# Building the state's phase table on GpSimd instead of VectorE, beside the third feed-forward

### What does this kernel compute?

```python
lam_bar = jnp.exp(lam * dt)                     # 32 groups x 64 complex states
b_bar = ((lam_bar - 1.0) / lam)[..., None] * b_c
bu = jnp.einsum('gpc,bsgc->sbgp', b_bar, u)
_, states = lax.associative_scan(combine, (a, bu), axis=0)   # state = lam_bar * state + bu
y = jnp.einsum('gcp,sbgp->bsgc', c_c, states).real + d_skip * u
```

### What was edited?

The six wide and five narrow instructions of each doubling move from the DVE generator to a new function, `StateTables.gpsimd`, which POOL runs in the block of the third feed-forward: 48 wide and 35 narrow instructions, each waiting for the one before. POOL starts when a new semaphore (`s5_unit_made`) says that DVE has made the cosine and sine of one step, scaled to unit length; DVE does this earlier in its list than before. The temporary columns of POOL lie in another row of `rowbuf`; the wide temporary stays in `work`. The last instruction of the angle doubling, a product with 2, becomes a sum.

What is left on DVE is cut in 16 pieces instead of 20, with the long ones split: the first has 7 instructions instead of 25. ACT takes its two sines after the third triple instead of the second. Two semaphores' names are shared between two kinds of stages to make room for the new ones.

```diff
@@ split_ffn_stage
-                if aside is not None and t.n == 1:
+                if aside is not None and t.n == 2:
                     aside.scalar(act)
...
             norm.gpsimd(pool)
+            if aside is not None:
+                aside.gpsimd(pool)
@@ StateTables.vector
         for n in range(9, 0, -1):
+            if n in (9, 5, 1):
+                yield
             mul(dt, dt, a)
             link(V.tensor_scalar(dt, dt, 1.0 / n, 1.0, ALU.mult, ALU.add))
-        yield
...
         for n in range(9, 1, -1):
+            if n in (7, 3):
+                yield
...
+        pr, pi_ = self.phases
+        link(V.memset(pr[:, :, 0:1], 1.0))
+        link(V.memset(pi_[:, :, 0:1], 0.0))
+        mul(t1, cs, cs)
+        mul(t2, sn, sn)
+        add(t1, t1, t2)
+        yield
+        link(V.tensor_scalar(t1, t1, -0.5, 1.5, ALU.mult, ALU.add))
+        mul(turn_re, cs, t1)
+        V.tensor_tensor(turn_im, sn, t1, ALU.mult).then_inc(self.unit.sem, 1)
...
-        n = 1
-        while n < T:
...
+    def gpsimd(self, pool):
...
+        def link(ins):
+            self.made += 1
+            ins.then_inc(self.steps.sem, 1)
+            pool.wait_ge(self.steps.sem, self.steps.base + self.made)
...
+        t1, t2, cs, sn = (c.rowbuf[:, 1, NT * n:NT * n + NT] for n in range(4))
+        pr, pi_ = self.phases
+        pool.wait_ge(self.unit.sem, self.unit.base + 1)
+        turn = [self.column(17), self.column(18)]
         n = 1
         while n < T:
...
+            mul(pr[:, :, new], pr[:, :, 0:n], wide(turn[0]))
+            mul(tmp, pi_[:, :, 0:n], wide(turn[1]))
             sub(pr[:, :, new], pr[:, :, new], tmp)
+            mul(pi_[:, :, new], pi_[:, :, 0:n], wide(turn[0]))
+            mul(tmp, pr[:, :, 0:n], wide(turn[1]))
             add(pi_[:, :, new], pi_[:, :, new], tmp)
             n *= 2
+            if n < T:
+                mul(t1, turn[0], turn[1])
+                mul(t2, turn[1], turn[1])
+                mul(cs, turn[0], turn[0])
+                sub(cs, cs, t2)
+                add(sn, t1, t1)
+                turn = [cs, sn]
```

More of the change, by code:

```diff
@@ L112, in ffn_stage @@
     gate_made, up_made, silu_made, weighed, hidden_made, hidden_used, summed = signals(
-        c, "gate_made", "up_made", "silu_made", "weighed", "hidden_made", "hidden_used", "summed")
+        c, "s_gate_summed", "s_up_summed", "silu_made", "weighed", "hidden_made", "hidden_used", "summed")
     steps = experts * G
@@ L510, in vector @@
             yield
+    def gpsimd(self, pool):
+        pass
     def advance(self):
@@ L1469, in __init__ @@
         self.c_re, self.c_im, self.decay, self.phases, self.readout = c_re, c_im, decay, phases, readout
-        self.reduced, self.sines = signals(c, "s5_angle_reduced", "s5_sines")
+        self.reduced, self.sines, self.unit, self.steps = signals(c, "s5_angle_reduced", "s5_sines", "s5_unit_made", "s5_phase_steps")
         self.column = lambda n: c.rowbuf[:, 0, NT * n:NT * n + NT]
@@ L1483, in vector @@
             self.lam_re, self.lam_im, self.log_dt, self.c_re, self.c_im, self.decay, self.phases, self.readout)
-        dt, a, theta, k, half, sh, sn, m, cs, cm1, nr, ni, inv, cr, ci, t1, t2 = (self.column(n) for n in range(17))
+        dt, a, theta, k, half, sh, sn, m, cs, cm1, nr, ni, inv, cr, ci, t1, t2, turn_re, turn_im = (
+            self.column(n) for n in range(19))
         two_pi = 2 * np.pi
@@ L1568, in vector, with gpsimd @@
                                     op0=ALU.mult, op1=ALU.subtract))
+        yield
         link(V.tensor_scalar(readout[:, 1, :], readout[:, 0, :], -1.0, None, ALU.mult))
[L1570 to L1579, removed]
+    def gpsimd(self, pool):
+        c, G = self.c, self.c.nc.gpsimd
+        self.made = 0
+        def link(ins):
+            self.made += 1
+            ins.then_inc(self.steps.sem, 1)
+            pool.wait_ge(self.steps.sem, self.steps.base + self.made)
+        mul = lambda o, x, y: link(G.tensor_tensor(o, x, y, ALU.mult))
+        add = lambda o, x, y: link(G.tensor_tensor(o, x, y, ALU.add))
+        sub = lambda o, x, y: link(G.tensor_tensor(o, x, y, ALU.subtract))
+        t1, t2, cs, sn = (c.rowbuf[:, 1, NT * n:NT * n + NT] for n in range(4))
+        pr, pi_ = self.phases
+        pool.wait_ge(self.unit.sem, self.unit.base + 1)
+        turn = [self.column(17), self.column(18)]
@@ L1580, in vector @@
         n = 1
         while n < T:
-            wide = lambda s: s.unsqueeze(2).to_broadcast([P, NT, n])
+            wide = lambda m: m.unsqueeze(2).to_broadcast([P, NT, n])
             tmp = c.work[:, 2 * D:2 * D + NT * n].rearrange("p (a k) -> p a k", a=NT)
             new = slice(n, 2 * n)
[L1585 to L1590, removed]
@@ L1591, in vector @@
-            sub(pr[:, :, new], pr[:, :, new], tmp)
[L1592 to L1599, removed]
+            mul(pr[:, :, new], pr[:, :, 0:n], wide(turn[0]))
+            mul(tmp, pi_[:, :, 0:n], wide(turn[1]))
+            sub(pr[:, :, new], pr[:, :, new], tmp)
+            mul(pi_[:, :, new], pi_[:, :, 0:n], wide(turn[0]))
@@ L1614, in advance @@
         self.sines.advance(1)
+        self.unit.advance(1)
+        self.steps.advance(self.made)
 UN, ZN, AN, BN = 0, 2, 4, 8
@@ L3504, in end_stage @@
     stored.advance(64)
-SIGNALS = ("stat_ready root_ready normed packed unloaded gains_loaded ffn_loaded0 ffn_loaded1 gate_made up_made "
+SIGNALS = ("stat_ready root_ready normed packed unloaded gains_loaded ffn_loaded0 ffn_loaded1 "
            "silu_made weighed hidden_made hidden_used summed first_loaded stored vector_chain scalar_chain "
```

3 lines of the change are left out of this document (2 added, 1 removed).

### What did one profiled run look like?

One profiled execution on the slowest core, in us unless ns is written; L12 is line 12 of the kernel. 1 busy time (PEld: TensorE's weight loads), 2 busy tenths in 40 slices (PEclk: granted clock), 3 DMA queues, 4 the chain that ended last, 5 costly groups with the idle time before them and its releaser, 6 DMA issues. The chain is left out here.

```text
span 3235.4 us, 46031 instructions
## 1 busy us (share of the span) xinstructions
PE 3078.5 (95%) x18426; PEld 2696.3 (83%) x18426; DVE 2413.7 (75%) x2718; ACT 1797.4 (56%) x2123; POOL 189.6 (6%) x101
## 2 busy tenths in 40 slices
PE   7998999998899899999999999998999999999997
PEld 6887788876688899899788989997888888888886
DVE  6656666898766666675766666757989989989998
ACT  4445444433244455454444554545777777777776
POOL 0001000002300001110000021100000000000000
PEclk9998999999999999999999999998999999999999
DMA  5552355543155533344554333437999999999995
GB/s 196 184 194 95 120 193 199 181 157 116 65 191 187 191 142 131 135 160 153 186 191 169 139 123 138 166 131 282 359 354 353 355 353 353 358 353 358 353 357 218
DMA packets 97704, 698.66 MB, mean 216 GB/s; under 512 B 10992, under 2 KB 11504, under 8 KB 14064
## 3 DMA queue, kind: packets, MB, share of 16 engines
q1 hardware_dynamic: 97520, 696.11, 58.3%
HBM read 693.97 MB, written 1.05 MB: 215 GB/s over the span
## 5 line engine op out<-in xcount | busy, mean ns | idle before, releaser
L879 PE MATMUL ps<-weight_high,act_parts 128*128 128x512 f32 (+2 forms) x2656 | 748.3, 364 | 11.4 <-DVE weight_low L3059 3.3
L879 PEld LDWEIGHTS ps<-weight_high,act_parts 128*128 128x128 f32 x2656 | 478.3, 190 | 91.4 <-issue 8.0
L879 PE MATMUL ps<-weight_low,act_parts 128*128 128x512 f32 (+2 forms) x1456 | 514.4, 353 | 0.0
L850 PE MATMUL ps<-act_parts,weight_high 128*128 128x512 f32 x1760 | 459.1, 396 | 8.8 <-DVE weight_low L705 8.5
L658 ACT ACTIVATE weight_high<-ring 128x2048 fp32r<-128x2048 f32 x108 | 206.6, 1914 | 310.9 <-PE ps L850 232.3
L850 PEld LDWEIGHTS ps<-act_parts,weight_high 128*128 128x128 f32 x1760 | 319.0, 190 | 69.7 <-DVE weight_low L705 11.3
L879 PE MATMUL ps<-act_parts,weight_low 128*128 128x256 f32 x1312 | 374.3, 285 | 0.0
L705 DVE TENSOR_TENSOR weight_low<-ring,weight_high 128x2048 fp32r<-128x2048 f32 x108 | 247.3, 2291 | 126.8 <-ACT weight_high L658 126.8
L879 PE MATMUL ps<-act_parts,weight_high 128*128 128x256 f32 x1792 | 331.8, 288 | 2.9 <-DVE weight_low L2555 2.9
L2555 DVE TENSOR_TENSOR weight_low<-ring,weight_high 128x2048 fp32r<-128x2048 f32 x82 | 196.1, 2396 | 158.6 <-PE ps L879 143.6
L879 PEld LDWEIGHTS ps<-weight_low,act_parts 128*128 128x128 f32 x1456 | 277.5, 191 | 35.6 <-issue 1.0
(11 more groups left out here) (445 smaller groups left out, 5718.7 us busy)
## 6 DMA issues: line engine op xcount, KB each, us to landing
ring<-in_l_moe_up SPq DMA_DIRECT2D x110, 1024.0 KB, 5.1
ring_more<-in_l_moe_down SPq DMA_DIRECT2D x110, 1024.0 KB, 4.9
ring<-in_l_w_in SPq DMA_DIRECT2D x92, 1024.0 KB, 4.8
vtm<-in_l_moe_gate SPq DMA_DIRECT2D x55, 1024.0 KB, 5.2
merged<-in_l_moe_gate SPq DMA_DIRECT2D x55, 1024.0 KB, 5.0
ring<-in_l_ffn_down SPq DMA_DIRECT2D x52, 1024.0 KB, 4.8
ring<-in_l_ffn_up SPq DMA_DIRECT2D x35, 1024.0 KB, 4.8
ring_more<-in_l_ffn_gate SPq DMA_DIRECT2D x32, 1024.0 KB, 4.8
```

The lines of the kernel that those rows point to most:

```text
L850: return c.nc.tensor.matmul(c.ps[:, bank, :], still, c.act[:, k, :, :].rearrange("p s t -> p (s t)"), start=k == 0, stop=k == KD - 1, skip ...
L879: ins = nc.tensor.matmul(out, still[a], moving[b], start=first and n == 0, stop=last and n == 2, skip_group_check=True)
```

### How long did it take before?

| what | us |
|---|---|
| median of three runs | 3237.45 |
| span of the profiled execution, first to last instruction | 3235.4 |
| PE busy in the span | 3078.5 (95%) |
| DVE busy in the span | 2413.7 (75%) |
| ACT busy in the span | 1797.4 (56%) |
| POOL busy in the span | 189.6 (6%) |

### What did the forecast say?

PE was busy 95% of the span; tables cost 17.62 us. Chain start 655.9 + 67.0 + conflict 35.2 = 758.1, odd mixer at 762.4: 3235.4 + 4.3 = 3239.7 span, plus 2.05 gives 3241.8 us; range 3226 to 3254.

### Faster or slower?

New time over old: 1.0023, so close to no change.

The changed kernel takes 3246.08 us (median of 9 runs), the kernel before 3238.93 in the same series (9 runs). The ratio is 1.0023, with an interval of 1.0014 to 1.0033: slower by 7 us, at the border of the 0.2% that counts as no change here. The profiled span is 3242.1 us against 3235.4, 6.7 us more. The forecast was 3241.8, 4.3 us more than before.

A forecast was written before the change was run, and what follows sets the result against it.

The forecast's parts named there:

- DVE's side alone: Third feed-forward: shorter DVE pieces fit PE's gaps and give back all 17.62 us; next stage would begin at 740.5.
- POOL's chain alone: Third feed-forward: 83 chained POOL instructions take 67.0 us (61 to 85) from 655.9, ending at 723 without anything in the way.
- the rival of slower products: POOL's products go at the rate of two full tiles: 7.2 us more, 3249 us; chance 0.05.
- The hand-over: POOL's wait for its own previous instruction: 0.07 us each, 83 times, 5.8 us in all.
- the dearer step: Rival at POOL's own semaphore: each chain step costs over 0.07 us; at 0.2 us 3249, at 0.29 us 3256; chance 0.25.
- The conflict: From 655.9 to the stage's end, DVE's two-SBUF-input instructions and POOL's block each other: 35.2 us added to the chain.
- the milder conflict: Rival: POOL's narrow instructions hardly touch SBUF, half of the 35.2 us may go; about 3226 us; chance 0.20.
- the sign of low parts of 4 to 6 us: Sign that the forecast is right: DVE's low parts in the last four triples take 4 to 6 us.
- its last sum at 754 us: Sign that the forecast is right: POOL's last sum ends between 752 and 762; the forecast put it at 758.1.
- Behind the last sum: Stage's end: hidden split at 758.4, PE's twelve matmuls 2.7 us, one sum into x about 0.7, barrier 0.58.
- The odd mixer: Stage behind the third feed-forward: forecast to begin at 762.4 instead of 758.08.
- the whole gain is eaten: Third feed-forward: the conflict takes back all of DVE's 17.62 us and 4.3 us more; forecast chance 0.50.

The follow-up runs named there:

- the run with even pieces: The kernel before, tables all on DVE and nothing on POOL, cut into twenty pieces of nearly equal estimated cost: 3236.26 us, ratio 0.9992.
- The best forms tried: Changed kernel, chain begun early, last doubling back on DVE: 3232.78 us; the same with POOL's 1024-element instructions cut in two: 3232.61 us.
- another program: The changed kernel with POOL's instructions of 1024 or 2048 elements cut into parts of 512: 3249.97 us, ratio 1.0034.

### Why the prediction came out as it did

The size was near (3241.8 against 3246.08, 0.13%), by a mechanism that holds inside the stage and a sum that lacks a term behind it. Part of the nearness is luck: the stage came out 2.5 us shorter than forecast and the odd mixer 4.9 us longer, errors of opposite sign. Of the 4.3 us that are left, 1.5 lie in the kernel before, which took 3238.93 us in this series instead of 3237.45.

- DVE's side alone: 17.62 us expected, 17.7 measured with the chain left out.
- POOL's chain alone: products of 2048 elements take 3.67 us and sums 4.62 where nothing is in the way, as the lines through the earlier trace rows gave them (3.6 and 4.5). So the rival of slower products, with 4.5 us for them, is out. The hand-over is (754.12 - 654.70 - 93.00) / 83 = 0.077 us, against 0.07 taken from the earlier trace rows: the dearer step, the rival with the largest chance, is out too.
- The conflict: 93.0 - 61.2 = 31.8 us on POOL instead of 35.2, so the milder conflict is out; its reason too, since the 35 narrow instructions took 21.7 us instead of 7.7. On DVE the delay fell more on the short instructions than on the low parts: behind 655 us twenty products and hidden splits took 29.4 us instead of about 8, fourteen low parts 41.2 instead of 32.1. So the sign of low parts of 4 to 6 us came but once (5.69 us), while POOL's products of 5.5 us behind a low part and its last sum at 754 us came as stated. The last sum ended at 754.1 and not at 758.1: 1.2 us from an earlier start, 3.4 from the conflict, less 0.6 for the hand-overs.
- Behind the last sum the step that was mis-sized within the stage: 2.7 + 0.7 + 0.58 = 3.98 us were put there, with one sum into x. The rows show 759.58 - 754.41 = 5.17: PE's last twelve products took 3.1 us, and DVE, freed late, still had the next stage's low part (2.28 us) and all four sums (2.47 us) in its queue. Together the stage is 1.8 us longer, where 4.3 were forecast.
- The odd mixer, +4.9 us, is the missing term. The forecast took the stages behind as shifted and otherwise unchanged. No run shows the pause or the chain to be the cause: the run with even pieces has neither and takes 136.0 us. Two profiles before and three after show that the length goes with the program. Over eleven different programs it took 131.8 to 136.9 us, and the kernel before has the shortest of all, so each of the ten changes tried loses 1 to 5 us there, whatever it wins in front. The loss comes with a lower granted clock; what in a program's timing decides where the clock falls is not shown, and so the cause of the 4.9 us stays open.

What the forecast put as "the whole gain is eaten" is thus shown: 17.7 us won on DVE, 19.5 lost to the two engines' turns (210.7 - 191.2), and 4.9 behind the stage. The best forms tried, 3232.6 and 3232.8 us, beat the kernel before by only 0.2%: they keep the 2048-element instructions of the chain off POOL.

### What carries over to other kernels?

Work moved to GpSimd doesn't run beside VectorE's, as the rows above show, when both read two operands from SBUF: count the turns, not the idle time, and ask how long the longest GpSimd instruction makes each VectorE instruction of the critical chain wait. Starting such a chain earlier moves that cost and doesn't remove it; taking its widest instructions away did most here (13.7 of 22.4 us). And when a change is worth few tenths of a per cent, compare the untouched stages too, by length and granted clock: here an unchanged stage took 1 to 5 us more in every variant.

### What did the runs show of the hardware that was not expected?

An unchanged stage of 131.8 us took 134.3 us when all engines reached it 1.2 us later behind an added instruction, at a granted clock of 0.76 instead of 0.88 in its first 14 us, and it did so by program and not by execution (131.8 and 131.9; 136.7, 136.9 and 136.9). With a pause of 11.2 us on PE at the end of the stage in front it was shorter (133.1 against 136.0), with one of 22.8 us in another program 136.9.

The turns are strict in the rows above: the low part that started 0.13 us behind a POOL product of 3.67 us ended 2.15 us after it (740.26 + 5.69 - 743.80), nearly its own 2.29, and the hidden splits fared alike at an eighth of its size. That the price goes by the length of the one POOL instruction in front, and hardly by the size of VectorE's own, was not expected to weigh so much. The Trainium skill, "SBUF — State Buffer", section "Who interferes with whom", states the exemption for at most one SBUF input; the reductions, which read PSUM, agree at 0.68 us.
